# Six modulation units as row products in four 32-column groups of TensorE

## Chip, cores and metric

One core of one Trainium2 chip runs the whole program in one launch. The metric is the device time of the launch in microseconds, as a median of several runs; lower is better. The engines in the rows are PE (TensorE matmuls), PEld (its weight loads), DVE (VectorE), ACT (ScalarE), POOL (GpSimd) and SP, which issues the loads of weights.

## What is computed

A decoder trunk of two layers over 256 tokens of width 1024. Every sub-layer is shifted, scaled and gated by numbers that come from one conditioning vector `c`:

```python
c_act = jax.nn.silu(c)                       # (1, 1024)
mod = c_act @ ada_w[l] + ada_b[l]            # (1, 6*1024), for each of two layers
sh1, sc1, g1, sh2, sc2, g2 = jnp.split(mod, 6, axis=-1)
h = rms_norm(x, mix_norm[l]) * (1 + sc1) + sh1
x = x + (1 + g1) * mixer(h)
h = rms_norm(x, ffn_norm[l]) * (1 + sc2) + sh2
x = x + (1 + g2) * channel_mixer(h)
```

Layer 0 has a recurrent mixer (in-projection, convolution over 4 tokens, gates, a scan, out-projection) and a dense channel mixer; layer 1 has attention over a window and a mixture of 8 experts. All weights are float32. The change touches only how the vector-matrix product `c_act @ ada_w` is made for layer 0.

## The kernel before

The modulation product is cut into 28 **units** of 512 columns, numbered v. Each is a 2 MB load into one of seven ring slots (1024 rows as 8 chunks of 128 partitions, by 512 columns). Units 0 to 3 are shift and scale of the first mixer, 4 and 5 its gate, 6 to 9 shift and scale of the dense mixer. SP issues the loads in one fixed order: units 0 to 3, the first half of the in-projection (`in0`), unit 4, `in1`, the gate matrices, units 5 and 6, `in2`, 7, 8, `in3`, 9, the out-projection, and then the weights of the dense mixer. A load into a slot waits until what lay there seven loads earlier has been used (`last_use`, which for modulation units comes from `ada_used`).

There are two ways to make a unit. **As chunk products** (`ada_chunks`, L1014 and L1016): VectorE multiplies each of the 8 chunks by its column of `c_act` and adds it to a 128x512 accumulator `ada_acc`. Then `ada(v)` on TensorE (L1554) sums the accumulator over the partitions by four matmuls against a column of ones, which also turns the row into 4 columns of 128; VectorE adds the bias (`ada`, L1022) and, after the last unit of a group, makes the factors (`affine`, L994). **As a row product** (`ada_as_row`, L1538): TensorE takes one column of `c_act` as the weights and streams the 512 columns of each chunk, eight matmuls that add up in one PSUM row; ScalarE copies that row out (L693) and four matmuls turn it (L1556). Unit 1 is made wholly in this way and unit 3 in half; all others are chunk products.

Every float32 product of this kind is two matmul instructions in the trace, so that eight chunks give 16 rows. `keep_clock` (L1493) is a filler: bf16 matmuls of 512 columns whose result nobody reads.

The order of work is written out by hand, one program for each engine, with semaphores between them; an engine does its list strictly in order. What matters here:

- TensorE: transposes of x, the sums of squares (`stats(0)`, L1530), 18 fillers, unit 1 as row, `ada(0)`, `ada(1)`, 8 fillers, the half of unit 3, `ada(2)`, `ada(3)`, 4 fillers, and then the mixer: in-projections (L1590), gates, and `ada(4)` to `ada(6)` between them. The out-projection (L1628) goes over the chunks k of its input: for k from 0 to 5 all eight column blocks, with `ada(7)`, `ada(8)`, `ada(9)` after k = 3, 4, 5; then for each block the last two chunks, and between the blocks the sums of squares of the new x (`stats(1)`).
- VectorE, around the out-projection: the products of the scan, `ada(6)`, half of unit 8, `ada(7)`, unit 9, `ada(8)`, four `dense_lo` (L1154: low halves of the first dense weights), `ada(9)`, and then the residual `xT` (L1167), block by block as the out-projection delivers it. ScalarE squares each block (L672) for `stats(1)`.
- ScalarE at the start: silu of c, the squares of x, the root (L674), small functions of one parameter (L687 to L690), the row copies, and then the modulated input `H` (L697), which the first in-projection waits for.

Of the kernel before, what the change touches and what calls it, by code (L numbers as in the profile page):

```python
# [70 lines left out]
def build(nc, x, c, positions, inv_freq, ada_w, ada_b, mix_norm, ffn_norm, a_w_in, a_conv_w, a_conv_b,  # L71
# [3 lines left out]
    with ctx:  # L75
# [89 lines left out]
            y = shared("y", [CAP, D])  # L165
            xg = shared("xg", [CAP, D])
        ada_acc = lambda v: (sqb if v % 4 < 2 else qw)[:, v % 2, :]
        ada_row = lambda v: dup[0:1, UC * (v // 2):UC * (v // 2) + UC]
        iota_i = rtmp[:, 0:NBLK * CAP].bitcast(I32)
        cosq = spare[:, 0:NB * HD].rearrange("p (b d) -> p b d", b=NB)  # L170
        sinq = spare[:, NB * HD:2 * NB * HD].rearrange("p (b d) -> p b d", b=NB)
# [181 lines left out]

        ADA_IN_DENSE = 15

        ADA_ON_PE = {1: 0, 3: KC // 2}

        def ada_sum_at(v):

            return v + 1 - (v >= 1)  # L360

        def ada_used(v):

            return (row_mm, 1) if v == 1 else (ada_mm, 4) if v == 3 else (ada_sum, ada_sum_at(v))

        def moe_order(experts):

# [149 lines left out]
        out_half = lambda a: bank[(4, 5, 0, 1)[a // 2]][:, SEQ * (a % 2):SEQ * (a % 2) + SEQ]  # L517
        stat_bank = lambda q: bank[6 if q == 1 else 4]

        row_bank = lambda v: bank[6 + v // 2]  # L520

        score_bank = lambda j: bank[2 + j]
        rows_bank = lambda i: bank[(6, 7, 0, 1)[i]]
        heads_bank = bank[6]
        turned_bank = bank[7]

        CONSTS = 14


        rows = [(pb_rows, 88, c[0]),  # L530
# [45 lines left out]
        @block.gpsimd  # L576
        def _(pool):
            made = Signal(consts)

            def do(ins):  # L580
                made.up(ins)
                pool.wait_ge(consts, made.n)

            do(nc.gpsimd.memset(eps[:, :], EPS))
            do(nc.gpsimd.memset(half_pi[:, :], math.pi / 2))
            do(nc.gpsimd.memset(ones[:, :], 1.0))
            do(nc.gpsimd.memset(mean_w[:, :], 1.0 / D))
            do(nc.gpsimd.affine_select(out=ident[:, :], in_=ones[:, :], compare_op=ALU.is_equal, fill=0.0, base=0,
                                       pattern=[[-1, P]], channel_multiplier=1))
            do(nc.gpsimd.affine_select(out=before[:, :], in_=ones[:, :], compare_op=ALU.is_gt, fill=0.0, base=0,  # L590
                                       pattern=[[1, P]], channel_multiplier=-1))
            do(nc.gpsimd.memset(mask[:, :], 0.0))
            for i, (sign, op) in enumerate(((1, ALU.is_ge), (-1, ALU.is_gt), (1, ALU.is_ge))):
                m = mask[:, i * P:(i + 1) * P]
                do(nc.gpsimd.affine_select(out=m, in_=m, compare_op=op, fill=NEG, base=0,
                                           pattern=[[-sign, P]], channel_multiplier=sign))
            do(nc.gpsimd.iota(iota_i[:, :], pattern=[[1, NBLK * CAP]], base=0, channel_multiplier=0))
            do(nc.gpsimd.tensor_copy(iota[:, :], iota_i[:, :]))
            do(nc.gpsimd.iota(tok_i[:, :, :], pattern=[[P, NB], [0, E]], base=0, channel_multiplier=1))
            do(nc.gpsimd.tensor_copy(tg[:, :, :, 0], tok_i[:, :, :]))  # L600
            assert made.n == CONSTS

            pool.wait_ge(rank_ready, 1)
            for e in range(E):
                for n in range(NB):
                    nc.gpsimd.tensor_scalar(pick(n, e), iota[:, 0:CAP], rank[:, 0, n, e:e + 1], None,
                                            ALU.is_equal).then_inc(pick_ready, 1)

            def gather(e):

                if e == 1:
                    pool.wait_ge(out_set, 16 * NB)
                else:
                    pool.wait_ge(xg_tp, e - 1)
                nc.gpsimd.indirect_dma_start(
                    out=xg[:, :], out_offset=None, in_=h_rows.ap(),
                    in_offset=bass.IndirectOffsetOnAxis(ap=lst_i[:, e:e + 1], axis=0)).then_inc(xg_in, 16)

            def scatter(e):

                if e < E - 1:
                    pool.wait_ge(y_ready, 2 * e + 2)
                    nc.gpsimd.tensor_tensor(y[:, :], y[:, :], g2row, ALU.mult).then_inc(y_scaled, 1)
                    pool.wait_ge(y_scaled, e + 1)
                else:
                    pool.wait_ge(y_last, 2)
                if e:
                    pool.wait_ge(y_added, 16 * e)
                nc.gpsimd.indirect_dma_start(
                    out=out[0], out_offset=bass.IndirectOffsetOnAxis(ap=lst_i[:, e:e + 1], axis=0),  # L630
                    in_=y[:, :], in_offset=None, compute_op=ALU.add).then_inc(y_added, 16)

            pool.wait_ge(lists_ready, 1)
            pool.wait_ge(h_stored, 16)
            pool.wait_ge(g2_done, 2)
            gather(1)
            for e in range(E):
                scatter(e)
                if e + 2 < E:
                    gather(e + 2)  # L640
            pool.wait_ge(y_added, 16 * E)
# [3 lines left out]
        def _(act):  # L645
# [17 lines left out]

            table(ACT.Silu)
            act.wait_ge(cols_ready, 1)
            then(nc.scalar.activation(cact[:, :], cols[:, CB_C:CB_C + 8], ACT.Silu), Signal(cact_ready))

            def norm(q, affines, chunks=KC):
                table(ACT.Sqrt)
# [13 lines left out]
                                                  bias=mod[:, sh0 + k:sh0 + k + 1]), h_sig)  # L683

            la, rd, tp = Signal(lam_a), Signal(row_done), Signal(tap_done)
            norm(0, [])
            then(nc.scalar.activation(lru[:, 0, :], cols[:, CB_LAM:CB_LAM + 8], ACT.Abs), la)  # L687
            then(nc.scalar.activation(lru[:, 1, :], lru[:, 0, :], ACT.Exp, scale=-1.0), la)
            act.wait_ge(lam_d, 1)
            then(nc.scalar.activation(lru[:, 3, :], lru[:, 2, :], ACT.Ln), la)  # L690
            for i, v in enumerate(ADA_ON_PE):
                act.wait_ge(row_mm, i + 1)
                then(nc.scalar.activation(ada_row(v), row_bank(v)[0:1, :], ACT.Copy), rd)  # L693
            for k in range(KC):
                act.wait_ge(xn_done, k // 2 + 1)
                act.wait_ge(mod_ready, 1)
# [54 lines left out]
            for i in range(4):  # L751
                act.wait_ge(yb_full, i + 1)
                then(nc.scalar.activation(B[:, 2 * i:2 * i + 2, :], side_bank(i)[:, :].rearrange("p (a n) -> p a n", a=2),
                                          ACT.Gelu_apprx_tanh), yf)

            def dense_hi(n):

# [216 lines left out]
        def _(dve):  # L974
# [24 lines left out]

            asum = Signal(ada_sum)  # L1000

            def ada_chunks(v, lo=0, hi=KC):

                for k in range(lo, min(hi, ADA_ON_PE.get(v, KC))):
                    ada_chunk(v, k)

            def ada_chunk(v, k):
# [6 lines left out]
                    then(v_.tensor_scalar(ada_acc(v), w, cact[:, 0:1], None, ALU.mult))  # L1014
                else:
                    then(v_.scalar_tensor_tensor(out=ada_acc(v), in0=w, scalar=cact[:, k:k + 1], in1=ada_acc(v),  # L1016
                                                 op0=ALU.mult, op1=ALU.add), asum if k == ADA_ON_PE.get(v, KC) - 1 else None)

            def ada(v):

# [30 lines left out]

            dve.wait_ge(cact_ready, 1)
            ld = Signal(lam_d)
            ada_chunks(0)
            norm(0)
            dve.wait_ge(lam_a, 2)
            then(v_.tensor_scalar(lru[:, 2, :], lru[:, 1, :], 1.0, None, ALU.add), ld)
            ada_chunks(2)
            ada(0)
            ada_chunks(3)  # L1060
            for v in range(1, 4):
                ada(v)

            then(v_.tensor_scalar(lru[:, 4, :], lru[:, 2, :], -1.0, None, ALU.add))
# [62 lines left out]
                variance(k)  # L1127
            for k in range(4, KC):
                gated(k)
            ada_chunks(8, 0, 4)  # L1130
            for k in range(KC):
                dve.wait_ge(lru_beta, k + 1)
                then(v_.tensor_tensor(G[:, k, :], G[:, k, :], Dd[:, k, :], ALU.mult))
# [20 lines left out]
                v_.tensor_tensor(dlo[:, n % WB, :], dense_raw(*dense_steps[n]), dhi[:, n % WB, :].bitcast(F32),  # L1154
                                 ALU.subtract).then_inc(dlo_ready, 1)

            ada(6)
            ada_chunks(8, 4)
            ada(7)
            ada_chunks(9)  # L1160
            ada(8)
            for n in range(WB):
                dense_lo(n)
            ada(9)
            for k in range(KC):
                dve.wait_ge(out_full, k // 2 + 1)
                then(v_.scalar_tensor_tensor(out=xT[:, k, :], in0=out_half(k), scalar=gate1[:, k:k + 1],  # L1167
# [314 lines left out]
        def _(pe):  # L1482
# [51 lines left out]
            def ada_as_row(v):  # L1534

                w = columns(("ada", v))
                for k in range(ADA_ON_PE[v], KC):
                    last = mm(row_bank(v)[0:1, :], cact[:, k:k + 1], w[:, k, :], start=k == ADA_ON_PE[v],  # L1538
                              stop=k == KC - 1)
                last.then_inc(row_mm, 1)  # L1540

            def ada(v):

                if v >= 2:
                    pe.wait_ge(ada_done, v - 1)
                by_row, by_sum = v in ADA_ON_PE, ADA_ON_PE.get(v, KC) > 0
                if by_row:
                    pe.wait_ge(row_done, v // 2 + 1)
                if by_sum:
                    pe.wait_ge(ada_sum, ada_sum_at(v))  # L1550
                for i in range(UC // P):
                    o, cols_i = bank[2 + v % 2][:, i:i + 1], slice(i * P, (i + 1) * P)
                    if by_sum:
                        last = mm(o, ada_acc(v)[:, cols_i], ones[:, 0:1], start=True, stop=not by_row)  # L1554
                    if by_row:
                        last = mm(o, ada_row(v)[:, cols_i], ones[0:1, 0:1], start=not by_sum, stop=True)  # L1556
                last.then_inc(ada_mm, 1)

            def project(name, src, after_tile):
# [12 lines left out]
                    after_tile(tk)  # L1572

            stats(0)
            keep_clock(bank[5][:, :], 18)
            pe.wait_ge(cact_ready, 1)
            ada_as_row(1)
            ada(0)
            ada(1)
            keep_clock(bank[5][:, :], 8)  # L1580
            ada_as_row(3)
            ada(2)
            ada(3)
            keep_clock(bank[5][:, :], 4)

# [66 lines left out]
            for k in range(KC - 2):  # L1652
                pe.wait_ge(mix_done, k + 1)
                for a in range(KC):
                    mix_out(a, k)
                if k > 2:
                    ada(k + 4)
            pe.wait_ge(mix_done, KC)
            for a in range(KC):
# [353 lines left out]
```

## Time and profile before

| what | value |
|---|---|
| median of 3 runs | 1487.99 us (1487.77 to 1493.46) |
| span of the profiled execution | 1490.2 us |
| TensorE busy in it | 1451.8 us, 97% of the span |
| VectorE busy in it | 1273.1 us, 85% |
| ScalarE busy in it | 991.3 us, 67% |
| HBM traffic | 325 GB/s over the span |

The page gives the span from the first to the last instruction, and no separate time for the profiled execution; the span lies 2.2 us over the median. The busy shares are means over stages that differ: the first 40 us load and modulate, 40 to 147 us are the recurrent mixer, 147 to some 500 us the dense mixer and attention, the rest the experts. The change lies in the first 135 us.

### The profile page before, as it was taken

Reading aid. Unit: us, or ns where it says so; the run is one execution under the profiler, and the core shown is the slowest. Engines: PE = TensorE matmul, PEld = TensorE weight load, DVE = VectorE, ACT = ScalarE, POOL = GpSimd, SP = SyncE. Lnnn points to the kernel's source line nnn. Section 1 sums busy time; section 2 is a strip of 40 time slices with the busy share of each in tenths; the row PEclk is TensorE's granted clock in tenths of the full one; section 3 lists DMA queues with packets and bytes.
Section 4 is the critical chain, followed back from the end, with each engine's and each line's share of the span. In section 5 each row is a group of like instructions: output and inputs, shape, how many; then the busy total and the mean of one; then the engine's idle time right before and its main releaser. Section 6 shows DMA issues by size and latency. Waiting matters only on the chain.

```text
span 1490.2 us, 19046 instructions
## 1 busy us (share of the span) xinstructions
PE 1451.8 (97%) x7504; PEld 1211.4 (81%) x7505; DVE 1273.1 (85%) x1525; ACT 991.3 (67%) x1186; POOL 75.1 (5%) x56
## 2 busy tenths in 40 slices
PE   8998999999988999999999999999999999999997
PEld 4887999999447778888888888888888888888885
DVE  6795998887677498899999999999999999999996
ACT  2561443433453388788888888888888888888884
POOL 1000000000000070010001001001001001000000
PEclk9999999999999899999999999999999999999999
DMA  9998489899632489999999999999999999999980
GB/s 356 358 364 305 147 283 338 284 339 345 220 114 82 173 321 372 333 369 386 390 363 382 392 372 375 394 375 368 394 384 361 393 382 361 393 391 366 379 311 16
DMA packets 222159, 485.46 MB, mean 326 GB/s; under 512 B 6160, under 2 KB 33008, under 8 KB 222064
## 3 DMA queue, kind: packets, MB, share of 16 engines
q1 hardware_dynamic: 217296, 474.04, 86.6%
q0 software_dynamic: 2160, 7.87, 2.1%
q10 hardware_dynamic: 2608, 2.27, 0.5%
q8 instruction: 62, 1.02, 0.3%
q14 instruction: 33, 0.27, 0.0%
HBM read 477.86 MB, written 6.29 MB: 325 GB/s over the span
## 4 chain that ended last, share of the span: by engine, by line
PE 94%; DVE 3%; ACT 1%; issue 1%; DMA 0%; ACTq 0%; POOL 0%; DVEq 0%
PE psum L1889 20%; PE psum L1891 20%; PE psum L1890 20%; PE psum L1674 5%; PE psum L1675 5%; PE psum L1676 5%; PE psum L1590 4%; PE psum L1486 3%; PE psum L1735 2%; PE psum L1569 2%; PE psum L1554 1%; PE psum L1628 1%; PE psum L1716 1%; PE psum L1530 1%; PE psum L1493 1%; PE psum L1538 1%
## 5 line engine op out<-in xcount | busy, mean ns | idle before, releaser
L1403 DVE TENSOR_TENSOR wlo<-ring,whi 128x1024 fp32r<-128x1024 f32 x672 | 814.9, 1236 | 73.4 <-ACT whi L880 52.0
L880 ACT ACTIVATE whi<-ring 128x1024 fp32r<-128x1024 f32 x672 | 711.9, 1061 | 178.2 <-PE psum L1891 177.5
L1889 PE MATMUL psum<-whi,xh 128*128 128x512 f32 x904 | 358.5, 397 | 3.7 <-DVE xl L1371 2.0
L1891 PE MATMUL psum<-wlo,xh 128*128 128x512 f32 x904 | 352.9, 390 | 0.0
L1890 PE MATMUL psum<-whi,xl 128*128 128x512 f32 x904 | 352.2, 390 | 0.0
L1889 PEld LDWEIGHTS psum<-whi,xh 128*128 128x128 f32 x904 | 169.8, 188 | 40.7 <-issue 3.9
L1891 PEld LDWEIGHTS psum<-wlo,xh 128*128 128x128 f32 x904 | 169.7, 188 | 36.3
L1890 PEld LDWEIGHTS psum<-whi,xl 128*128 128x128 f32 x904 | 170.0, 188 | 33.6
L1889 PE MATMUL psum<-whi,hh 128*128 128x512 f32 x440 | 172.0, 391 | 0.0
L1891 PE MATMUL psum<-wlo,hh 128*128 128x512 f32 x440 | 171.3, 389 | 0.0
L1890 PE MATMUL psum<-whi,hl 128*128 128x512 f32 x440 | 171.2, 389 | 0.0
L766 ACT ACTIVATE dhi<-ring 128x1024 fp32r<-128x1024 f32 x72 | 75.9, 1059 | 94.8 <-PE psum L1676 92.6
L1674 PE MATMUL psum<-fh,dhi 128*128 128x256 f32 x384 | 109.6, 285 | 3.8 <-DVE fl L1185 2.5
L1675 PE MATMUL psum<-fl,dhi 128*128 128x256 f32 x384 | 109.4, 285 | 0.0
L1676 PE MATMUL psum<-fh,dlo 128*128 128x256 f32 x384 | 109.3, 285 | 0.0
L1154 DVE TENSOR_TENSOR dlo<-ring,dhi 128x1024 fp32r<-128x1024 f32 x72 | 87.9, 1225 | 11.0 <-ACT dhi L766 8.8
L1891 PEld LDWEIGHTS psum<-wlo,hh 128*128 128x128 f32 x440 | 82.6, 188 | 17.4
L1890 PEld LDWEIGHTS psum<-whi,hl 128*128 128x128 f32 x440 | 82.6, 188 | 16.9
L1889 PEld LDWEIGHTS psum<-whi,hh 128*128 128x128 f32 x440 | 82.6, 188 | 16.8
L1674 PEld LDWEIGHTS psum<-fh,dhi 128*128 128x128 f32 x384 | 74.4, 194 | 4.5 <-issue 3.0
L1676 PEld LDWEIGHTS psum<-fh,dlo 128*128 128x128 f32 x384 | 74.5, 194 | 0.0
L1675 PEld LDWEIGHTS psum<-fl,dhi 128*128 128x128 f32 x384 | 74.5, 194 | 0.0
(273 smaller groups left out, 1600.6 us busy)
## 6 DMA issues: line engine op xcount, KB each, us to landing
ring<-in_m_w_gu SPq DMA_DIRECT2D x112, 2048.0 KB, 11.4
ring<-in_m_w_down SPq DMA_DIRECT2D x56, 2048.0 KB, 10.9
ring<-in_ada_w SPq DMA_DIRECT2D x24, 2048.0 KB, 16.1
ring<-in_f_w_gu SPq DMA_DIRECT2D x24, 1024.0 KB, 12.8
ring<-in_f_w_down SPq DMA_DIRECT2D x6, 2048.0 KB, 14.4
ring<-in_a_w_in SPq DMA_DIRECT2D x4, 2048.0 KB, 20.0
ring<-in_kv_ada_w SPq DMA_DIRECT2D x4, 2048.0 KB, 8.2
ring<-in_a_w_out SPq DMA_DIRECT2D x2, 2048.0 KB, 16.5
```

What stands on the lines that cost most here:

```text
L766: nc.scalar.activation(dhi[:, n % WB, :], dense_raw(t, part), ACT.Copy).then_inc(dhi_ready, 1)
L880: nc.scalar.activation(whi[:, n % WB, :], moe_raw(n), ACT.Copy).then_inc(hi_ready, 1)
L1154: v_.tensor_tensor(dlo[:, n % WB, :], dense_raw(*dense_steps[n]), dhi[:, n % WB, :].bitcast(F32), ALU.subtract).then_inc(dlo_ready, 1)
L1403: v_.tensor_tensor(wlo[:, n % WB, :], moe_raw(n), whi[:, n % WB, :].bitcast(F32), ALU.subtract).then_inc(lo_ready, 1)
L1486: return nc.tensor.transpose(dst, src, i)
L1590: return mm(side_bank(T % 4)[:, SEQ * a:SEQ * a + SEQ], w[:, k, i * P:(i + 1) * P], H[:, k, :], **how)
L1674: mm(o, hi, xs[0], start=start, stop=False, skip_group_check=True)
L1675: mm(o, hi, xs[1], start=False, stop=False, skip_group_check=True)
L1676: return mm(o, lo, xs[0], start=False, stop=stop, skip_group_check=True)
L1889: mm(o, hi, whi[:, b, c0:c0 + 512], start=start, stop=False)
L1890: mm(o, lo, whi[:, b, c0:c0 + 512], start=False, stop=False)
L1891: return mm(o, hi, wlo[:, b, c0:c0 + 512], start=False, stop=stop)
```

## The change

Units 0, 1, 2, 3, 8 and 9 (`ADA_ROWS`) become row products on TensorE; units 4 to 7, and those from 10 on, stay chunk products. A row product no longer adds its eight chunks up in one PSUM row. The weights are `cpad`, 32 columns for each chunk of which the first is the chunk's column of `c_act` and the others are zero, and chunk k writes PSUM partitions 32 (k mod 4) to 32 (k mod 4) + 31. So chunks 0 to 3 go to four different column groups of TensorE, and chunks 4 to 7 add to them. ScalarE copies all 128 partitions to `ada_acc(v)`, where VectorE's accumulator was, and `ada(v)` sums them with ones as for any other unit; the turning matmuls at L1556 are gone.

`cpad` is cleared by one more memset on GpSimd among the constants, and its columns are filled by one more instruction on ScalarE. At the start TensorE's order is now: unit 0 as row, 4 fillers, `ada(0)`, unit 1, 4 fillers, `ada(1)`, 4 fillers, unit 2, 4 fillers, `ada(2)`, 4 fillers, unit 3, 3 fillers, `ada(3)`, 4 fillers. Units 8 and 9 are made in the out-projection, after k = 0 and after k = 1. On VectorE the chunk products of the six units go, and with them their place in the order: the four `dense_lo` now stand behind `ada(6)` to `ada(9)`.

```diff
-        ada_row = lambda v: dup[0:1, UC * (v // 2):UC * (v // 2) + UC]
+        cpad = dup[:, 0:32 * KC].rearrange("p (k m) -> p k m", k=KC)
...
-        ADA_ON_PE = {1: 0, 3: KC // 2}
+        ADA_ROWS = (0, 1, 2, 3, 8, 9)
...
-            return (row_mm, 1) if v == 1 else (ada_mm, 4) if v == 3 else (ada_sum, ada_sum_at(v))
+            return (row_mm, ada_row_at(v)) if v in ADA_ROWS else (ada_sum, ada_sum_at(v))
...
+            do(nc.gpsimd.memset(cpad[:, :, :], 0.0))
...
-            then(nc.scalar.activation(cact[:, :], cols[:, CB_C:CB_C + 8], ACT.Silu), Signal(cact_ready))
+            cr = Signal(cact_ready)
+            then(nc.scalar.activation(cact[:, :], cols[:, CB_C:CB_C + 8], ACT.Silu), cr)
+            then(nc.scalar.activation(cpad[:, :, 0], cact[:, :], ACT.Copy), cr)
...
+            def row_out(v):
+                act.wait_ge(row_mm, ada_row_at(v))
+                if v >= 4:
+                    act.wait_ge(ada_mm, v - 3)
+                then(nc.scalar.activation(ada_acc(v), row_bank(v)[:, :], ACT.Copy), rd)
...
             norm(0, [])
+            row_out(0)
+            row_out(1)
             then(nc.scalar.activation(lru[:, 0, :], cols[:, CB_LAM:CB_LAM + 8], ACT.Abs), la)
             then(nc.scalar.activation(lru[:, 1, :], lru[:, 0, :], ACT.Exp, scale=-1.0), la)
+            row_out(2)
             act.wait_ge(lam_d, 1)
             then(nc.scalar.activation(lru[:, 3, :], lru[:, 2, :], ACT.Ln), la)
-            for i, v in enumerate(ADA_ON_PE):
-                act.wait_ge(row_mm, i + 1)
-                then(nc.scalar.activation(ada_row(v), row_bank(v)[0:1, :], ACT.Copy), rd)
+            row_out(3)
...
+            row_out(8)
+            row_out(9)
...
-            ada_chunks(0)
             norm(0)
...
-            ada_chunks(2)
-            ada(0)
-            ada_chunks(3)
-            for v in range(1, 4):
+            for v in range(4):
                 ada(v)
...
-            ada_chunks(8, 0, 4)
...
-            ada(6)
-            ada_chunks(8, 4)
-            ada(7)
-            ada_chunks(9)
-            ada(8)
+            for v in range(6, 10):
+                ada(v)
             for n in range(WB):
                 dense_lo(n)
-            ada(9)
...
-                for k in range(ADA_ON_PE[v], KC):
-                    last = mm(row_bank(v)[0:1, :], cact[:, k:k + 1], w[:, k, :], start=k == ADA_ON_PE[v],
-                              stop=k == KC - 1)
+                for k in range(KC):
+                    j = 32 * (k % 4)
+                    last = mm(row_bank(v)[j:j + 32, :], cpad[:, k, :], w[:, k, :], start=k < 4, stop=k >= 4)
...
-            keep_clock(bank[5][:, :], 18)
-            pe.wait_ge(cact_ready, 1)
+            pe.wait_ge(cact_ready, 2)
+            ada_as_row(0)
+            keep_clock(bank[5][:, :], 4)
+            ada(0)
...
+                if k == 0:
+                    pe.wait_ge(yb_free, 4)
+                    ada_as_row(8)
+                elif k == 1:
+                    pe.wait_ge(row_done, ada_row_at(8))
+                    ada_as_row(9)
+                elif k > 2:
                     ada(k + 4)
```

## Rows read from the trace of the kernel before

**Rows 1.** The page: its span, and the chain's shares of the span by engine.

```profile
span 1490.2 us, 19046 instructions
PE 94%; DVE 3%; ACT 1%; issue 1%; DMA 0%; ACTq 0%; POOL 0%; DVEq 0%
```

**Rows 2.** The chain that ended last, 80 to 134 us: start, duration, what.

```profile
105.97 13.81 PE psum L1628 x64
119.79 0.80 PE psum L1554 x8
...
120.88 0.50 DVE sqb L1014
...
121.40 0.77 DVE sqb L1016
...
127.11 4.63 DVE dlo L1154 x4
...
132.05 0.49 DVE xT L1167
```

**Rows 3.** The same chain, 15 to 41 us.

```profile
16.99 3.88 PE psum L1493 x18
20.88 6.96 PE psum L1538 x16
27.84 0.98 PE psum L1554 x8
...
40.39 0.85 PE psum L1590 x2
```

**Rows 4.** Instructions in order of time, 8 to 134 us: start, duration, engine, line.

```profile
8.46 0.64 PE L1486 MATMUL psum<-ident,B 128*128 128x128 f32 x2 [0.68 <-DMA B<-in_a_lambda]
...
15.04 5.29 SPq L552 DMA_DIRECT2D ring<-in_a_w_in  x1
...
27.93 0.59 ACT L693 ACTIVATE dup<-psum 1x512 f32<-1x512 f32 x1 [2.12 <-PE psum L1538]
...
38.67 0.16 DVE L1022 TENSOR_TENSOR mod<-psum,cols 128x4 f32<-128x4 f32 x1 [2.27 <-PE psum L1556]
...
40.18 14.77 PE L1590 MATMUL psum<-H,ring 128*128 128x256 f32 x64
...
133.83 1.13 PE L1530 MATMUL psum<-B,mean_w 128*128 128x256 f32 x4 [1.00 <-ACT B L672]
```

**Rows 5.** DMA issues of 15.02 to 18 us: count, size, microseconds from issue to landing.

```profile
ring<-in_a_w_in SPq DMA_DIRECT2D x1, 2048.0 KB, 19.8
```

**Rows 6.** Windows: length, busy per engine (count), granted PE clock, DMA share, GB/s.

```profile
20.00:25.00 5.00, 5.00 (x15) 1.04 (x13) 4.76 (x8) 0.69 (x1) 0.00 (x0) 1.00 1.05 387
185.00:190.00 5.00, 5.00 (x44) 5.00 (x44) 4.86 (x7) 2.12 (x2) 0.00 (x0) 1.00 0.00 0
```

**Rows 7.** TensorE in order of time, attention: products that write 64 partitions each.

```profile
433.34 0.43 PE L1772 MATMUL psum<-G,vt 128*64 128x128 f32 x2
433.61 0.27 PE L1773 MATMUL psum<-G,vt 128*64 128x128 f32 x1
433.62 0.32 PE L1772 MATMUL psum<-G,vt 128*64 128x128 f32 x1
433.72 0.27 PE L1773 MATMUL psum<-G,vt 128*64 128x128 f32 x1
433.78 0.27 PE L1772 MATMUL psum<-G,vt 128*64 128x128 f32 x1
433.83 0.27 PE L1774 MATMUL psum<-G,vt 128*64 128x128 f32 x1
...
444.05 0.38 PE L1774 MATMUL psum<-G,vt 128*64 128x128 f32 x2
444.36 0.60 PE L1493 MATMUL psum<-ones,ident 128*128 128x512 bf16 x2
```

**Rows 8.** Windows again, where the granted clock (third number from the end) falls.

```profile
35.00:40.00 5.00, 5.00 (x29) 3.93 (x29) 1.28 (x8) 1.40 (x3) 0.00 (x0) 0.84 1.05 386
40.00:45.00 5.00, 5.00 (x20) 4.24 (x20) 4.62 (x12) 3.99 (x7) 0.00 (x0) 0.82 1.07 371
145.00:150.00 5.00, 2.58 (x13) 2.61 (x14) 4.89 (x13) 1.46 (x4) 0.00 (x0) 0.76 1.08 360
```

More of the change, by code:

```diff
@@ L354, in build, with ada_row_at @@
         ADA_IN_DENSE = 15
-        ADA_ON_PE = {1: 0, 3: KC // 2}
+        ADA_ROWS = (0, 1, 2, 3, 8, 9)
+        def ada_row_at(v):
+            return ADA_ROWS.index(v) + 1
         def ada_sum_at(v):
-            return v + 1 - (v >= 1)
+            return v + 1 - sum(r <= v for r in ADA_ROWS)
         def ada_used(v):
-            return (row_mm, 1) if v == 1 else (ada_mm, 4) if v == 3 else (ada_sum, ada_sum_at(v))
+            return (row_mm, ada_row_at(v)) if v in ADA_ROWS else (ada_sum, ada_sum_at(v))
         def moe_order(experts):
@@ L518, in build @@
         stat_bank = lambda q: bank[6 if q == 1 else 4]
-        row_bank = lambda v: bank[6 + v // 2]
+        row_bank = lambda v: bank[6 + v % 2] if v < 4 else bank[7]
         score_bank = lambda j: bank[2 + j]
@@ L525, in build @@
         turned_bank = bank[7]
-        CONSTS = 14
+        CONSTS = 15
         rows = [(pb_rows, 88, c[0]),
@@ L1000, in _, with ada_chunks @@
             asum = Signal(ada_sum)
-            def ada_chunks(v, lo=0, hi=KC):
-                for k in range(lo, min(hi, ADA_ON_PE.get(v, KC))):
+            def ada_chunks(v):
+                for k in range(KC):
                     ada_chunk(v, k)
@@ L1016, in ada_chunk @@
                     then(v_.scalar_tensor_tensor(out=ada_acc(v), in0=w, scalar=cact[:, k:k + 1], in1=ada_acc(v),
-                                                 op0=ALU.mult, op1=ALU.add), asum if k == ADA_ON_PE.get(v, KC) - 1 else None)
+                                                 op0=ALU.mult, op1=ALU.add), asum if k == KC - 1 else None)
             def ada(v):
@@ L1536, in ada_as_row @@
                 w = columns(("ada", v))
-                for k in range(ADA_ON_PE[v], KC):
-                    last = mm(row_bank(v)[0:1, :], cact[:, k:k + 1], w[:, k, :], start=k == ADA_ON_PE[v],
-                              stop=k == KC - 1)
+                for k in range(KC):
+                    j = 32 * (k % 4)
+                    last = mm(row_bank(v)[j:j + 32, :], cpad[:, k, :], w[:, k, :], start=k < 4, stop=k >= 4)
                 last.then_inc(row_mm, 1)
@@ L1545, in ada @@
                     pe.wait_ge(ada_done, v - 1)
[L1546 to L1549, printed above, removed]
+                if v in ADA_ROWS:
+                    pe.wait_ge(row_done, ada_row_at(v))
+                else:
                     pe.wait_ge(ada_sum, ada_sum_at(v))
                 for i in range(UC // P):
[L1552 to L1556, printed above, removed]
+                    last = mm(bank[2 + v % 2][:, i:i + 1], ada_acc(v)[:, i * P:(i + 1) * P], ones[:, 0:1],
+                              start=True, stop=True)
                 last.then_inc(ada_mm, 1)
@@ L1574, in _ @@
             stats(0)
-            keep_clock(bank[5][:, :], 18)
-            pe.wait_ge(cact_ready, 1)
+            pe.wait_ge(cact_ready, 2)
+            ada_as_row(0)
+            keep_clock(bank[5][:, :], 4)
+            ada(0)
             ada_as_row(1)
-            ada(0)
+            keep_clock(bank[5][:, :], 4)
             ada(1)
-            keep_clock(bank[5][:, :], 8)
+            keep_clock(bank[5][:, :], 4)
+            pe.wait_ge(row_done, 1)
+            ada_as_row(2)
+            keep_clock(bank[5][:, :], 4)
+            ada(2)
+            keep_clock(bank[5][:, :], 4)
+            pe.wait_ge(row_done, 2)
             ada_as_row(3)
-            ada(2)
+            keep_clock(bank[5][:, :], 3)
             ada(3)
```

1 line of the change is left out of this document (removed).

## The prediction

> **What bounds the kernel now.** I read the page first: 94% of the chain that ended last is TensorE and 3% VectorE [rows 1]. So time is won where TensorE gets work earlier or has less of it, or in the few places where VectorE is the chain. The chain in order of time then shows which of these the change meets. From 40.39 to 119.79 us it is TensorE without a gap; its last piece there is the out-projection, which starts at 105.97 us [rows 2]. Behind `ada(7)` it goes over to VectorE: unit 9 as chunk products from 120.88 us (0.50, then seven of 0.77), the four `dense_lo` from 127.11 us (4.63 us), and only then the residual at 132.05 us [rows 2]. TensorE waits 1.00 us for that residual's square [rows 4]; sums, root and normalized input hang on it, and the dense mixer on these. Before 40.39 us the chain is TensorE too, but much of it is filler and turning: 18 fillers in 3.88 us, the row product of unit 1 in 6.96 us, `ada(0)` in 0.98 us [rows 3].
>
> The third view is of the loads. From 20 to 25 us they move 387 GB/s at a share of 1.05 [rows 6], so they are saturated. `in0` is issued at 15.04 us [rows 4] and lands 19.8 us later [rows 5], at 34.84 us; unit 3, one load of 5.3 us ahead of it, at about 29.5 and unit 2 at about 24.2. No engine can begin the in-projection before 34.84 us; it now begins at 40.18 [rows 4]. At most 5.3 us are to be had there.
>
> **A new row product, R.** Sixteen matmuls took 6.96 us [rows 3], 0.435 us each, one behind the other. In four groups each has four of them: 1.74 us. That groups do run at once is shown in the attention: two products that write partitions 0 to 63 and 64 to 127 have their matmuls 0.05 to 0.06 us apart, where those of one group lie 0.11 apart (L1773 at 433.61 and 433.72), and the second group (L1772 at 433.62) starts 0.28 us behind the first (433.34) [rows 7]. In the program six matmuls stand between these two starts, as they do between the first and the fourth group here, so I add 0.28. Between the last of those (the second of the two from 444.05, 0.11 later, 0.11 long) and a filler on the full array at 444.36 lie 0.09 us [rows 7]; I take 0.2 for going in and out. **R = 1.74 + 0.28 + 0.2 = 2.2 us.** The bounds are 1.74 (nothing added) and 7.2 (no overlap). I take the value near the lower one because the nearest row shows the full factor of two for two groups, and nothing in the trace suggests that the array stops there.
>
> The Trainium skill ("TensorE: Matmul & The Clock Gate", "Measured speedup vs the span model") gives 2.38 times for three column groups of 32; an estimate by that, 6.96 / 2.38 = 2.9 us for R, would put the sum below at +7.4 us. The trace has no case of three or four groups; for two it shows the full factor between the matmuls.
>
> **The start.** The sums end at 16.99 us [rows 3]; the second small ScalarE instruction for `cpad` stands ahead of the squares and I give it 0.2. From 17.2 us TensorE then has four R (8.8), 23 fillers up to `ada(3)` at 3.88 / 18 = 0.22 (5.0), and four `ada` at 0.98 (3.9): `ada(3)` ends at 34.9 us. ScalarE's copies (0.59 [rows 4]; now 128 partitions instead of one, but the same 512 columns) lie under four fillers of 0.9; without these each would cost 0.6. The rows of units 2 and 3 would start at about 26 and 31 us, after their landings. From the end of the last turning matmul (38.57, 0.1 ahead of the bias at 38.67) to the first product of the in-projection (40.18) pass 1.6 us [rows 4]; so it begins at 36.5 us, after `in0`. The filler behind `ada(3)` is over by then. **Gain 3.6 us.** What else is removed here costs nothing and gives nothing: VectorE's chunk products of units 0, 2 and 3 ran beside TensorE's chain. The memset on GpSimd delays the first fillers, which are followed by a wait of 0.68 us for a load [rows 4]; without that wait it would cost its own length.
>
> **The mixer, 40 to 106 us.** The chain here is TensorE alone and all of its instructions stay, so it moves 3.6 us forward as a whole, if its inputs are there. I put the loads in their order at 5.3 us for 2 MB: out-projection and `in3` still land ahead of their use by 1.5 us or more. VectorE keeps units 4 to 7; the half of unit 8 that goes away lay beside TensorE. The out-projection starts at 102.4 us.
>
> **Its first six chunks.** In the kernel before, six chunks of 13.81 / 4 = 3.45 us and three `ada` of 0.80 [rows 2] bring TensorE to 129.1 us. Now two R come on top: 102.4 + 20.7 + 2.4 + 4.4 = 129.9 us at the end of `ada(9)`. The wait for the copy of row 8 is covered by chunk 1 (3.45 us). ScalarE's two copies stand ahead of its high halves of the dense weights, which nobody needs before 130 us. Ring slots of units 8 and 9 come free earlier; loads are not what the dense mixer waits for (0 GB/s at 185 to 190 us beside a TensorE that is busy throughout [rows 6]), so that is worth nothing.
>
> **VectorE behind it.** Unit 9 is gone from the chain, some 6 us. But `dense_lo` was done while TensorE was still in chunk 5; now it stands behind `ada(9)`, for which VectorE waits with nothing else to do. The residual therefore starts at 129.9 + 0.1 + 0.4 (bias and factors, with their gaps) + 4.63 + 0.1 = 135.2 us, against 132.05 [rows 2]. That is **3.2 us later**, and the rest follows it one to one, since the chain passes through residual, square and sums. In one formula: shift = 3.2 + 6 (R - 2.2), for each R lies six times on the path. The floor is set by `in0`: even at R = 1.74 about 0.4, so there is no gain to forecast.
>
> The sum against the profiled execution is 1490.2 + 3.2 = 1493.4; its span lies 2.2 over the median, and against the median it is 1487.99 + 3.2 = **1491.2 us**.
>
> **The clock.** In the profile the granted clock is full but for some stretches at half, 1.2 GHz: its mean is 0.84 and 0.82 in the windows around 40 us, behind `ada(2)` and `ada(3)` with their one-column matmuls, and 0.76 around 147 us, behind a wait [rows 8]. From the out-projection's fourth block (129.9 + 3.45 = 133.4) to the first sums (residual + 1.8 = 137.0) TensorE will now stand 3.6 us, in place of 1.00 [rows 4]; a half clock behind this may add 1 to 2 us, one at the first in-projection as much. From below, the lower clock that now meets the in-projection may stay away, worth 0.7. I leave both out of the point and keep -1 and +4 for the range.
>
> **Rivals.** *(a) Matmuls start in program order.* The two matmuls of a chunk lie in one group and must follow each other; if a later group may not pass a waiting one, only the second half of one chunk and the first of the next overlap: nine slots of 0.435 and 0.2, R = 4.1, shift +14.6, 1502.6 us. That is the case on the slower side; it decides from R = 2.9 on, where the shift passes 7.4. Two groups at a time and no more would give nearly the same (R about 3.9). Against it: in the attention L1772 of the second product starts at 433.62, ahead of L1774 of the first at 433.83, which stands before it in the program [rows 7]. For it: four streams of float32 at once are nowhere in the trace. The Trainium skill ("TensorE: Matmul & The Clock Gate", "The mechanism" of Part 3) states that matmuls start and end strictly in program order; by that rule this case would hold, and the rows just named disagree. *(b) No overlap of 32-column groups:* R = 7.2, shift +33, 1521 us; the change would not do what it says. *(c) A gain:* a faster start by more than `in0` allows, or a residual that doesn't wait for `dense_lo`; the order of the program excludes both, and something I haven't seen would be needed, at 1478 us or so.
>
> **Chances.** Four groups at once 0.70 (of which 0.07 over +7.4, with R near 2.7 or a half clock in both places), (a) 0.18, (b) 0.06, (c) 0.03, something slower that I haven't seen 0.03. A measurement can tell about 0.5%, 7.4 us, from no change. Faster 0.03, slower 0.07 + 0.18 + 0.06 + 0.03 = 0.34, same 0.63. The likeliest case alone spans 1488 to 1497 (R 1.9 to 2.6, clock -1 to +4). The range reaches on to (a), 1503, and leaves out (b), (c) and the unseen.
>
> **What would show it.** Right: L1538 at 16 matmuls in about 2 us, with starts of four groups between one another; the first in-projection at 36 to 37 us; the out-projection near 102; `dense_lo` right behind `ada(9)` and the residual near 135. Wrong: row products of 4 or 7 us, an in-projection that starts after 40 us, or a residual that starts before 131.

## The result, and the profile after

The changed kernel takes 1495.89 us (median of 20 runs, 1491.93 to 1499.25) against 1491.51 us for the kernel before (20 runs, 1487.76 to 1495.44); ratio 1.0027, 95% interval 1.0018 to 1.0035. That is 4.0 us more (2.7 to 5.2): a small loss, but clear of the noise. Single executions of either kernel spread over some 7 us, so the one that each profile shows says little of the ratio by its span (1491.9 against 1490.2 us [rows 1]); what the profile shows better is where each stage starts.

The spread goes with TensorE's mean granted clock, which is listed for most runs. The changed kernel's four executions at 0.993 of full clock took 1491.9 to 1493.7 us, its two at 0.987 took 1498.8 and 1499.3. The profiled one is among the four (1493.69 us), and that of the kernel before was at 0.990: the two profiles are not at like clock, and their spans make the change look cheaper than it is. At like clock, with the runs of the kernel before that stand beside the experiments, the medians differ by 3.2 us at 0.993 (4 against 7 runs) and by 4.6 at 0.990 (7 against 4).

The page of the changed kernel, as in [rows 1]:

```profile
span 1491.9 us, 19141 instructions
PE 91%; DVE 3%; DMA 2%; ACT 1%; SPq 1%; issue 1%; POOL 0%; ACTq 0%; DVEq 0%
```

Loads are now on the chain with 2%. Where they are shows in its instructions in order of time, at the start (start, duration, engine, line; in brackets the idle time before and what ended it):

```profile
15.97 1.92 PE L1547 MATMUL psum<-ring,dup 128*32 128x512 f32 x16
...
29.50 1.92 PE L1547 MATMUL psum<-ring,dup 128*32 128x512 f32 x16 [0.58 <-DMA ring<-in_ada_w]
...
33.42 0.16 DVE L1039 TENSOR_TENSOR mod<-psum,cols 128x4 f32<-128x4 f32 x1 [5.11 <-PE psum L1559]
...
34.92 10.38 PE L1602 MATMUL psum<-H,ring 128*128 128x256 f32 x47 [0.73 <-DMA ring<-in_a_w_in]
...
50.47 0.70 PE L1632 MATMUL psum<-C,ring 128*128 128x256 f32 x2 [1.49 <-DMA ring<-in_a_gx_w]
...
135.99 1.98 PE L1538 MATMUL psum<-B,mean_w 128*128 128x256 f32 x4 [3.27 <-ACT B L679]
```

A row product takes 1.92 us for sixteen rows, where that of unit 1 took 7.03 in the kernel before:

```profile
20.81 7.03 PE L1538 MATMUL psum<-ring,cact 128*1 128x512 f32 x16
```

The last unit's bias is added at 33.42 us (38.67 before [rows 4]), and the first in-projection starts at 34.92 in place of 40.18: 5.3 us earlier, and what it waits for is `in0` itself. At the gates, 50.47 us, TensorE waits 1.49 us for their matrices; in the kernel before it came to the gates at 54.79 us and did not wait. The last row answers to 133.83 in [rows 4]: the wait for the residual's square is 3.27 us in place of 1.00.

The chain that ended last, around the out-projection, answers to [rows 2]:

```profile
101.76 3.45 PE psum L1640 x16
105.22 1.85 PE psum L1547 x16
107.07 3.65 PE psum L1640 x16
110.72 1.85 PE psum L1547 x16
...
128.37 0.80 PE psum L1559 x8
...
129.26 0.17 DVE mod L1039
...
129.66 1.40 DVE dlo L1166 x2
131.07 0.88 issue
131.94 2.35 DVE dlo L1166 x2
134.30 0.41 DVE xT L1175
```

The out-projection starts 4.2 us earlier than before (105.97). The two row products take 4.1 us of that back: 1.85 each, and 0.2 each by which the matmuls right behind them take longer (3.65 in place of 3.45). Behind `ada(9)`, which ends at 129.17, VectorE makes the bias, the factors and then four `dense_lo` (129.66 to 134.3; the 0.88 of "issue" in the middle is no gap on the engine, whose own rows have one block of 4.63 us). The residual starts at 134.21 us by the engine's rows, 2.2 us later than in the kernel before. Before `ada(7)` VectorE has nothing to do for 15.75 us:

```profile
120.57 0.16 DVE L1039 TENSOR_TENSOR mod<-psum,cols 128x4 f32<-128x4 f32 x1 [15.75 <-PE psum L1559]
...
134.21 2.04 DVE L1175 SCALAR_TENSOR_TENSOR xT<-psum,gate,xT 128x256 f32<-128x256 f32 x4
```

So the lead of 5.3 us at 35 us is a deficit of 2.2 us at 134: 1.1 lost at the gates, 4.1 at the row products, 2.3 behind them.

The granted clock falls at another place than in [rows 8]. In the stages up to the dense mixer the kernel before had its stretches at half clock around 40 and 147 us; this is the window in the changed kernel (columns as in [rows 6]):

```profile
135.00:140.00 5.00, 4.01 (x11) 3.25 (x12) 1.18 (x3) 1.26 (x2) 0.00 (x0) 0.66 1.08 360
```

### The profile page after: what moved, and what is told of

Read it like the earlier page. It is cut to its first block, busy times and chain, and to the rows that moved or that the text cites. A ratio compares the mean times of both kernels' runs of the same rounds, so it can differ in the third digit from the quotient of the medians.

```text
span 1491.9 us, 19141 instructions
## 1 busy us (share of the span) xinstructions
PE 1447.1 (97%) x7565; PEld 1205.2 (81%) x7566; DVE 1247.2 (84%) x1489; ACT 994.1 (67%) x1191; POOL 75.3 (5%) x57
## 4 chain that ended last, share of the span: by engine, by line
PE 91%; DVE 3%; DMA 2%; ACT 1%; SPq 1%; issue 1%; POOL 0%; ACTq 0%; DVEq 0%
PE psum L1907 20%; PE psum L1909 20%; PE psum L1908 20%; PE psum L1692 5%; PE psum L1693 5%; PE psum L1694 5%; PE psum L1602 3%; PE psum L1494 3%; PE psum L1753 2%; PE psum L1573 2%; PE psum L1640 2%; DMA ring<-in_ada_w 1%; PE psum L1559 1%; DMA ring<-in_a_gx_w 1%; PE psum L1734 1%; PE psum L1538 1%
```

## The experiments

All were run with the kernel before beside them on the same chip; ratios are to that.

**Do the four groups run at once?** All eight chunks in one group, and in two (the same edit with `k % 2` and 64 partitions):

```diff
-                then(nc.scalar.activation(ada_acc(v), row_bank(v)[:, :], ACT.Copy), rd)
+                then(nc.scalar.activation(ada_acc(v)[0:32, :], row_bank(v)[0:32, :], ACT.Copy), rd)
...
-                    j = 32 * (k % 4)
-                    last = mm(row_bank(v)[j:j + 32, :], cpad[:, k, :], w[:, k, :], start=k < 4, stop=k >= 4)
+                    j = 32 * (k % 1)
+                    last = mm(row_bank(v)[j:j + 32, :], cpad[:, k, :], w[:, k, :], start=k < 1, stop=k >= 7)
...
```

In the part left out, the sum over the partitions takes only the 32 or 64 that were written.

One group. Expected:

> The changed kernel with all eight chunks of a row product in one 32-column group (output partitions 0 to 31 alone are copied and summed). Theory A (the four groups really run at once): sixteen matmuls of 0.43 us one behind the other, 7.0 us for a row product in place of 1.85; four of them delay the in-projection from 34.9 to about 54 us, two lie in the out-projection; 29 to 31 us slower than the changed kernel. Rival (the groups share something and the gain was in the 32 columns or in the copy of all partitions): a row product of less than 5 us.

Two groups. Expected:

> The changed kernel with the chunks in two 32-column groups (output partitions 0 to 63). Theory A: time goes with the number of matmuls in a group, eight of 0.43 us, 3.55 us for a row product; in-projection at about 40.5 us, 3.4 us more in the out-projection: 8 to 10 us slower than the changed kernel. Rival (the gain stops at two groups, and four give no more): 1.9 to 2.0 us and no change.

Measured: one group 1525.93 us (2 runs), ratio 1.023 (1.0204 to 1.0257); two groups 1504.83 us (4 runs), ratio 1.0083 (1.006 to 1.0106). Against the changed kernel that is some 30 and 9 us. In order of time, one row product inside the out-projection, first with one group:

```profile
123.48 7.05 PE L1547 MATMUL psum<-ring,dup 128*32 128x512 f32 x16
```

and with two:

```profile
109.81 3.63 PE L1547 MATMUL psum<-ring,dup 128*32 128x512 f32 x16
```

7.05, 3.63 and 1.92 us for one, two and four groups: the time goes with the matmuls in a group, but for 0.1 to 0.2 us. In the changed kernel the first four begin together (TensorE, 105.14 to 105.3 us):

```profile
105.15 0.64 PE L1547 MATMUL psum<-ring,dup 128*32 128x512 f32 x4
```

The in-projections start at 54.99 and 41.31 us, where 54 and 40.5 were expected. Theory A holds, and the rival of pairs is out.

**The order on VectorE.** `dense_lo` ahead of `ada(9)` again, all else as changed:

```diff
-            for v in range(6, 10):
+            for v in range(6, 9):
                 ada(v)
             for n in range(WB):
                 dense_lo(n)
+            ada(9)
```

> The changed kernel with one move on VectorE: the four dense_lo stand ahead of ada(9) again, as in the kernel before. Theory A (the gain of the start is given back partly by dense_lo, which stands bare behind ada(9)): dense_lo runs from 125 to 130 us beside chunk 5 of the out-projection, and the residual starts when its first block is there, near 131.0 us in place of 134.2; TensorE's wait behind it falls from 3.3 to under 1 us. 3 to 5 us faster than the changed kernel, 0.999 to 1.000 of the kernel before. Theory B (the two row products on TensorE's path are the whole loss, and the order on VectorE is harmless): no change against the changed kernel, 1.0027 of before.

Measured: 1490.95 us (12 runs), ratio 0.9998 (0.9984 to 1.0012). Its chain:

```profile
128.82 0.79 PE psum L1560 x8
129.60 1.85 PE psum L1641 x8
...
131.56 0.49 DVE xT L1176
```

Between `ada(9)` and the residual there is now only the first block of the out-projection (1.85 us); VectorE has gone from the chain. From the end of `ada(9)` to the residual pass 1.96 us, where it was 5.04: 3.1 us less. The residual comes only 2.65 us earlier than in the changed kernel, since the out-projection started 0.45 us later in this execution. The ratio is lower by 0.0029 (4 us, with about 2.4 us of uncertainty in the difference). Theory A holds; B is out.

**The row products in the out-projection.** Units 8 and 9 as chunk products again, at their old places, while units 0 to 3 stay row products:

```diff
-        ADA_ROWS = (0, 1, 2, 3, 8, 9)
+        ADA_ROWS = (0, 1, 2, 3)
...
-                if k == 0:
-                    pe.wait_ge(yb_free, 4)
-                    ada_as_row(8)
-                elif k == 1:
-                    pe.wait_ge(row_done, ada_row_at(8))
-                    ada_as_row(9)
-                elif k > 2:
+                if k > 2:
                     ada(k + 4)
```

> The changed kernel with units 8 and 9 as chunk products on VectorE again, in the places and the order of the kernel before; units 0 to 3 stay row products. Theory A: the out-projection starts at 101.7 us as in the changed kernel, no row product lies in it, VectorE's chain behind ada(7) is as long as before, and the residual starts 4.2 us ahead of the kernel before, at 127.8: 0.997 of before. Rival (a shift of the front is absorbed later, because the loads set the pace of the dense mixer): the residual as early, but 1.000 of before.

Measured: 1487.71 us (12 runs), ratio 0.9975 (0.9961 to 0.9989): 3.7 us faster than the kernel before (1.6 to 5.8). Its start, in order of time, and the residual on its chain:

```profile
17.00 1.92 PE L1550 MATMUL psum<-ring,dup 128*32 128x512 f32 x16
...
35.52 14.05 PE L1605 MATMUL psum<-H,ring 128*128 128x256 f32 x64 [0.73 <-DMA ring<-in_a_w_in]
```

```profile
128.25 0.49 DVE xT L1178
```

The residual starts 3.8 us ahead of [rows 2] (4.2 were expected; the in-projection started 0.6 later in this execution). A shift of the front reaches the end of the kernel; the rival, no gain at all, is out.

**Idle time on VectorE in place of time on TensorE.** The same kernel with VectorE's order changed, and beside it that order alone on the kernel before (the cut shows the first; in the second the two halves of unit 8 stay where they were):

```diff
-            ada_chunks(8, 0, 4)
...
             ada(6)
-            ada_chunks(8, 4)
-            ada(7)
-            ada_chunks(9)
-            ada(8)
+            ada_chunks(8)
+            ada_chunks(9)
             for n in range(WB):
                 dense_lo(n)
-            ada(9)
+            for v in range(7, 10):
+                ada(v)
```

With row products for units 0 to 3, expected:

> As the kernel with row products for units 0 to 3 alone, with VectorE's order changed: the chunk products of units 8 and 9 directly behind ada(6), then the four dense_lo, and only then ada(7), ada(8), ada(9). Theory A: VectorE stands idle from 104.7 to 120.5 us in the changed kernel and has 12 us for the chunk products and 4.6 for dense_lo; all is done by about 121.5 us, and the residual starts with the first block of the out-projection, 101.7 + 20.7 + 2.4 + 1.8 = 126.6 us, 5.3 us ahead of the kernel before: 0.9964 of before (1486.2 where before is 1491.5). Rival (VectorE's chunk products slow down TensorE or ScalarE by their memory traffic, or the accumulators are not free so early): 0.997 or more, as with the old order.

On the kernel before, expected:

> The kernel before, with VectorE's order alone changed: unit 9's chunk products and the four dense_lo ahead of ada(7), ada(8), ada(9). No new row product, the start as before. Theory A: TensorE's out-projection starts at 106.0 as before, its first blocks are there at 130.9 us and the residual starts then, 1.1 us ahead of 132.05; 0.9992 of before, hardly to be told from no change. Rival (VectorE's chain behind ada(7), 11.4 us, is lost time as a whole): 6 us or more, 0.996.

Measured: 1488.73 us, ratio 0.9979 (0.997 to 0.9988), with the row products; 1490.67 us, 0.9994 (0.9982 to 1.0006), the order alone (12 runs each). The chain of the first:

```profile
120.87 3.56 PE psum L1641 x16
124.43 0.79 PE psum L1560 x8
125.21 1.85 PE psum L1641 x8
...
127.16 0.49 DVE xT L1176
```

The mechanism is as said: the chain is TensorE's up to the first block, and the residual starts 4.9 us ahead of the kernel before. But the ratio is no better than with the old order, where 0.0011 was to be had; the two intervals overlap, and I don't call it shown either way. One thing speaks against it in its own profile: a stretch at half clock among the experts, which the profile with the old order does not have there:

```profile
585.00:590.00 5.00, 5.00 (x29) 4.30 (x28) 4.40 (x5) 4.45 (x5) 0.00 (x0) 1.00 0.97 369
590.00:595.00 5.00, 5.00 (x26) 4.76 (x26) 1.75 (x4) 0.16 (x1) 0.54 (x1) 0.61 0.96 347
595.00:600.00 5.00, 5.00 (x17) 4.00 (x16) 1.50 (x2) 2.12 (x2) 0.64 (x1) 0.71 0.49 183
```

It falls 2.2 us into a row of matmuls of two columns (the lists of tokens) and costs some 3 us. But it can't be put down to the order: with the old order the same matmuls, from 592.3 us on, kept the full clock,

```profile
590.00:595.00 5.00, 5.00 (x36) 4.57 (x35) 4.82 (x5) 3.33 (x4) 0.00 (x0) 1.00 0.90 311
```

and the twelve executions with the old order lie between 0.987 and 0.995 of full clock among themselves. The order alone, on the kernel before (its chain):

```profile
107.29 13.81 PE psum L1627 x64
...
132.52 0.49 DVE xT L1166
```

The residual starts 25.2 us behind the start of the out-projection, in place of 26.1: the 1 us that was expected, and too little to be told from no change.

**The clock behind the wait.** Twelve fillers where TensorE waits for the residual:

```diff
+                if a == 3:
+                    pe.wait_ge(ada_done, 9)
+                    keep_clock(bank[2][:, :], 12)
                 if a % 2 and a > 2:
                     stats(1, [a // 2 - 1])
```

> The changed kernel with 12 fillers (2.6 us) on TensorE ahead of the first sums of squares in the out-projection, where it waits 3.3 us for the residual. Theory C (the half clock at 136.1 to 139.5 us in the changed kernel comes from this wait, and its cost lies on the chain): no half clock there; the four matmuls of the first sums and the eight behind them take 2.9 us in place of 4.5; but a half clock may come later, behind the next wait. 0 to 1.7 us faster than the changed kernel. Theory A alone (the clock's place doesn't matter for the sum, since a half clock falls behind the residual in the kernel before, too, at 147.6 to 151.0): within 0.7 us of the changed kernel.

Measured: 1495.38 us (12 runs), ratio 1.0025 (1.0011 to 1.0039), as the changed kernel. Its windows, and rows in order of time:

```profile
140.00:145.00 5.00, 5.00 (x24) 4.41 (x25) 1.07 (x3) 1.26 (x2) 0.00 (x0) 1.00 0.87 284
...
155.00:160.00 5.00, 5.00 (x32) 5.00 (x32) 4.77 (x13) 2.66 (x6) 0.00 (x0) 0.69 0.75 239
```

```profile
50.97 0.70 PE L1632 MATMUL psum<-C,ring 128*128 128x256 f32 x2 [2.03 <-DMA ring<-in_a_gx_w]
...
138.06 2.04 DVE L1175 SCALAR_TENSOR_TENSOR xT<-psum,gate,xT 128x256 f32<-128x256 f32 x4
...
153.43 0.36 PE L1695 MATMUL psum<-fh,dhi 128*128 128x256 f32 x1 [2.54 <-DVE fl L1193]
```

The clock is full behind the wait now, and falls at the start of the dense mixer instead. From the residual to the first dense product pass 15.37 us (17.05 in the changed kernel, 15.37 in the kernel before); but from the residual to the last dense product 237.2, 237.4 and 237.2. In these three executions the lower clock's place changes nothing in the sum; the 1.7 us are paid at one place or at the other. A stretch can also stay away: the profiles of the order alone (above) and of the last kernel (below) have full clock all the way from the residual to the last dense product, and there it takes 235.7 and 235.8 us. In this execution the wait at the gates was 2.03 us, and a stretch at half clock behind it, from 52 us on, cost the mixer another 3.3; that is how one execution comes out at 1496.4. Up to the fillers its program is that of the changed kernel, so this is a second execution of that, with the residual 3.9 us later than in the first.

**The wait at the gates.** One swap in the order of the loads, on the changed kernel:

```diff
         in_unit(0)
         ada_unit(4)
-        in_unit(1)
         unit("gates", [
...
             (gate_full, KC))
+        in_unit(1)
```

> The changed kernel with one swap in the order of the loads: the gate matrices (1 MB) ahead of the second half of the in-projection (2 MB). In the changed kernel TensorE waits 1.5 us for the gate matrices at 50.5 us, which the kernel before does not. Theory A (what the start gains beyond 4.2 us is lost at this load): no wait there, the second half lands at about 50.5 us, ahead of its use at 51.5; the out-projection starts near 100.2 in place of 101.6 and everything behind it 1.3 to 1.5 us earlier, 1.0017 of before. Rival (the wait only moves to the second half of the in-projection): no change, 1.0027.

Measured: 1496.08 us (12 runs), ratio 1.0027 (1.0015 to 1.0039): no gain. The gates start at 48.83 us without a wait, but the out-projection at 101.97. The time is lost at the last gates (instructions in order of time):

```profile
66.77 0.49 DVE L1031 TENSOR_SCALAR qw<-ring,cact 128x512 f32<-128x512 f32 x1
...
67.29 5.47 DVE L1033 SCALAR_TENSOR_TENSOR qw<-ring,cact,qw 128x512 f32<-128x512 f32 x7
...
72.80 3.06 DVE L1112 SCALAR_TENSOR_TENSOR C<-psum,cols,C 128x255 f32<-128x255 f32 x6
...
74.42 0.67 PE L1632 MATMUL psum<-C,ring 128*128 128x256 f32 x2 [0.85 <-issue]
...
75.97 0.67 PE L1632 MATMUL psum<-C,ring 128*128 128x256 f32 x2 [0.45 <-issue]
```

The convolution that they need stands on VectorE behind the chunk products of unit 6. The rival was right that the wait moves, but not to the load that it named.

**What beats both.** Row products for units 0 to 3, units 8 and 9 early on VectorE, the swap of the loads; and the same with the last convolution ahead of unit 6:

```diff
-            ada_chunks(6)
             for k in range(6, KC):
                 conv(k)
+            ada_chunks(6)
```

Without this last move, expected:

> Row products for units 0 to 3 alone, units 8 and 9 as chunk products directly behind ada(6), dense_lo behind them (as in the run of that order), and the gate matrices loaded ahead of the second half of the in-projection. Theory A: both gains add; the out-projection at 100.3 us, the residual at 125.7 us in place of 132.05 before, 6.3 us earlier: 0.996 of before. Rival (the gains of the front end are lost to the clock, which falls at other places): 0.998 as without the swap.

With it, expected:

> The kernel with row products for units 0 to 3, units 8 and 9 early on VectorE and the gate matrices loaded first, with one more move on VectorE: the convolution of the last two blocks ahead of unit 6's chunk products. In the changed kernel with the swapped loads TensorE's last gates waited 0.85 and 0.45 us at 74.4 and 76.0 us, because that convolution (72.8 us) stood behind unit 6 (66.8 to 72.8). Theory A: these two waits go, and what the swap gained is kept: the out-projection near 99.9 us in place of 101.2, the residual near 125.3, 0.996 of before. Rival (a next load takes the wait's place, the second halves of the out-projection or of the in-projection): out-projection at 101 us again, 0.997.

Measured: 1487.79 us (9 runs), ratio 0.9966 (0.9952 to 0.9979), and 1485.35 us (11 runs), ratio 0.9955 (0.9941 to 0.9969). In the first the out-projection starts at 101.2 us (100.3 were expected, before the wait at the last gates was known). The chain of the second:

```profile
100.16 13.81 PE psum L1641 x64
...
123.45 1.85 PE psum L1641 x8
...
125.39 0.50 DVE xT L1176
```

The residual starts at 125.4 us, 6.7 us ahead of the kernel before and 8.8 ahead of the changed one, and the ratio is what these 6.7 us are of the whole. The two ratios can't be told apart; what the last move does is shown by the out-projection alone, which starts 1.2 us earlier.

## Why the prediction was right, point by point

The forecast was 1491.2 us on a median of 1487.99, a shift of +3.2 us and "same", with 3.2 us as the delay of the residual. Measured were +4.0 us (2.7 to 5.2) and, in the profiled execution, a residual 2.2 us later. The kernel before itself came out 3.5 us higher over 20 runs than over the three that were shown, so the sum is to be compared by its shift. The path is the one that was forecast, but for the wait at the gates, down to the step at which it turns from gain to loss. That the size came out so near is in part luck: the start gained 1.7 us more than forecast, of which the gates took 1.1, and the two products and `dense_lo` cost 0.3 and 0.2 less.

**R.** Predicted 2.2 us, measured 1.85 on the chain and 0.2 in the matmuls behind it, 2.05 together. The overlap of four groups was right. One addition was not: the 0.28 us between the groups of the attention [rows 7] is no delay of a later group as such. Four groups whose chunks alternate begin together (the four at 105.15); why the attention's second group starts late is not shown, for as many matmuls stand ahead of it in the program as here ahead of the fourth group. What is left over 4 x 0.435 is 0.3 us for going in and out, where I took 0.2.

**The start.** Predicted 36.5 us, measured 34.92, the landing of `in0`. 1.2 us of the difference lie ahead of the row products: the sixteen matmuls of the sums took 3.72 us in place of 4.69 in this execution, and the first row product starts at 15.97 instead of 17.2. This changes from one execution to the next: of the seven other profiles with this start four agree with it (15.9 to 16.0 us), and in three (`dense_lo` first, the start alone, VectorE's new order) the first row product begins at 17.0 to 17.15, as forecast, and the in-projection at 35.4 to 35.6, again behind a wait for `in0`. From the first row product to the end of `ada(3)` pass, in the changed kernel, 17.4 us where I had 17.7; the shorter row products would give more, but a wait of 0.58 us for unit 3 took part of it. That `in0` is the floor was in the text; that it would be reached was not. With it the lowest shift in the text, 0.4 us at R = 1.74, is 0.6: 3.2 less 1.7 at the start and 0.9 in the out-projection.

**The mixer.** "It moves forward as a whole, if its inputs are there" failed by 1.1 us. Of the loads I named `in3` and the out-projection; the gate matrices, which stand six loads ahead of `in3`, were not worked out, and with the lead of 5.3 us they are late by 1.5. At the 3.6 us that I forecast this step would have held, by an estimate: the gates would have begun at 51.2 us (54.79 less 3.6), and their matrices were there at 50.4. The clock gave 0.5 us of it back: the in-projection no longer runs into the half clock of [rows 8].

**The out-projection.** `ada(9)` predicted to end at 129.9, measured 129.17. The two row products added 4.1 us where I had 4.4.

**`dense_lo`.** Predicted 5.2 us from the end of `ada(9)` to the residual, measured 5.04. The run with the old order took 3.1 us of it away, the time by which `dense_lo` outlasts the first block of the out-projection. Without this step the changed kernel is at 0.9998 (0.9984 to 1.0012), not to be told from the kernel before: the loss that the ratio shows is this step. One reading in the forecast was wrong without harm to the sum: in the kernel before `dense_lo` was not done in chunk 5 but ran to 131.74 us and was the chain there [rows 2].

**One to one.** The run with the start alone agrees: 3.8 us at the residual, 3.7 (1.6 to 5.8) at the end. It does not hold for every single profile against the median of its runs: 2.2 us against 4.0 (2.7 to 5.2) for the changed kernel, 4.9 against 3.1 (1.8 to 4.5) for VectorE's new order.

**The clock.** The longer wait did bring the half clock, as I had put in the range, at 136 us. It added 1.7 us there, but the dense mixer then had full clock where it had half before, so the sum over both is nil. I had counted it as a possible addition; between these two executions it was a move.

**The rivals.** (a) and (b) are excluded by 7.05, 3.63 and 1.92 us. The Trainium skill's rule on program order ("TensorE: Matmul & The Clock Gate", "The mechanism" of Part 3) would have given R = 4.1 by that reading; the four matmuls that start at 105.15 us disagree with it, as the attention's rows did. The Trainium skill's 2.38 times for three groups ("TensorE: Matmul & The Clock Gate", "Measured speedup vs the span model") stands against 3.7 for four here (7.05 / 1.92).

What stays open: the ratio's +4.0 us lies over the 1.7 to 2.2 us of the one profile. For the spans this goes with the clock: the profiled execution was at 0.993, the one that it is compared with at 0.990, and at like clock the medians differ by 3.2 to 4.6 us. What of the rest lies ahead of the residual is not shown. A stretch at half clock behind the wait at the gates, as in the profile with the fillers, makes an execution 3 us longer, but the swap that takes this wait away did not lower the median.

## What to carry to other kernels

Work moved off an engine frees nothing by itself; ask what the freed engine does next, and put that there. Here VectorE had 15.75 us of idle time in front of a wait, and the run with its new order shows that the chunk products of units 8 and 9 and `dense_lo` fit in front of the residual: the two units did not have to be moved at all, and the kernels that left them on VectorE are the faster ones. And a list that is cut loses the order that covered other work: look for what stands behind the first wait that is left, and at each load in turn, not only at those that were late before.

## What was not expected of the hardware

Float32 matmuls of 32 columns in four column groups scale almost fully: 7.05, 3.63 and 1.92 us for the same sixteen rows in one, two and four groups. A stretch at half clock can fall where TensorE's rows show no gap: among the experts it fell 2.2 us into a row of two-column matmuls (granted clock 0.61 and 0.71 in the two windows of 5 us). But the same matmuls kept the full clock in another profile, and the twelve executions of one kernel, that with the start alone, lie between 0.987 and 0.995 of full clock and between 1494.4 and 1482.7 us. So a stretch in one profile is no evidence for an edit, and at some 3 us it is the size of what this change was about.
